# Joins between projections: last output chunks and first next chunks taken stream by stream, residual products moved to VectorE

## The diff under test

In the four joins of two streams, the last output chunks (j 6 and 7 of a feed-forward layer, chunks 2 and 3 of attn_out0) are multiplied for the latents first and then for the context, as matmuls of 256 columns in place of 512, and the latents' chain of norms runs while TensorE multiplies the context's part. The first two chunks of the next projection are taken in the same way, all tiles of the latents and then all of the context, with the context's sums and factors between the latents' products. The products x·y go from GpSimd to VectorE (`meet`), scaled y is no longer written by ScalarE but the scale is applied by VectorE with the norm factor, and ScalarE writes `h_hi` alone, while VectorE recomputes the value for `h_lo`. The first chunks of the attention input projection become the keys and values (`IN_ORDER`), and the heads' norms shift accordingly. Two modulation chunks move from the "wide" work to a batch before the second layer, and the wide work no longer stands at the last up chunk of a half (`UP_STEPS`).

```diff
-        BATCH = {"start": (0, 8), "norm0.1": (24, 8), "norm1.0": (32, 6), "mix1a": (38, 10), "mix1b": (48, 10)}
-        WIDE_AT = 58
+        BATCH = {"start": (0, 8), "norm0.1": (24, 8), "norm1.0": (32, 8), "mix1a": (40, 10), "mix1b": (50, 10)}
+        WIDE_AT = 60
...
+        UP_STEPS = list(range(FFN_UP - 1)) + list(range(FFN_CH, FFN_CH + FFN_UP - 1))
         def wide_after(name, at):
-            first, steps = {"ffn0a": (58, list(range(11)) + list(range(19, 30))),
-                            "ffn0b": (80, list(range(11)) + list(range(19, 30))),
-                            "ffn1a": (102, list(range(10)) + list(range(19, 27)))}.get(name, (0, []))
+            first, steps = {"ffn0a": (60, UP_STEPS), "ffn0b": (80, UP_STEPS), "ffn1a": (100, UP_STEPS)}.get(name, (0, []))
...
+        IN_ORDER = (4, 6, 3, 0, 1, 5, 2, 7, 8, 9)
+        in_at = IN_ORDER.index
         for l in range(DEPTH):
             n = T1 if l == DEPTH - 1 else T2
-            ITEMS[f"in{l}"] = [tt(0, 1, n=n)] * 3 + [tt(0, n=T2) + [("V", 128, 128, (0, 1, 2, 3))], tt(0, 1, n=T2),
-                               tt(0, n=T2) + [("V", 128, 128, (0, 1, 2, 3))],
-                               [("V", 0, 256, (0, 1)), ("V", 0, 256, (2, 3))]] + [tt(0, 1, n=n)] * 3
+            by_columns = [tt(0, 1, n=n)] * 3 + [tt(0, n=T2) + [("V", 128, 128, (0, 1, 2, 3))], tt(0, 1, n=T2),
+                                                tt(0, n=T2) + [("V", 128, 128, (0, 1, 2, 3))],
+                                                [("V", 0, 256, (0, 2)), ("V", 0, 256, (1, 3))]] + [tt(0, 1, n=n)] * 3
+            ITEMS[f"in{l}"] = [by_columns[c] for c in IN_ORDER]
...
+        split_from = lambda name: {"attn_out0": 4, "attn_out1": KT}.get(name, 6)
+        streams = lambda name: (0,) if name == "attn_out1" else (0, 1)
+        OUT_PARTS = {name: [(j, streams(name)) for j in range(split_from(name))] +
+                     [(j, (x,)) for x in (0, 1) for j in range(split_from(name), KT)] for name in JOIN}
+        tokens = lambda ss: slice(T1 * ss[0], T1 * ss[-1] + T1)
+        chain_bank = lambda x: (psum[4 + 2 * x], psum[5 + 2 * x])
...
+                sum_a, sum_c = joint_of(name)[0], joint_of(name)[2]
+                added = [(k, x) for x in streams(name) for k in range(KT)]
+                prior = [None]
+                def add():
+                    k, x = added.pop(0)
+                    cols = tokens((x,))
+                    pool.wait_ge(*W("scaled", (k, x)))
+                    pool.tensor_tensor(X[:, k, cols], X[:, k, cols], Y[:, k, cols], ALU.add).then_inc(*T("x_added", (k, x)))
+                for j, ss in OUT_PARTS[name]:
+                    if j in (0, KT - 1):
                         continue
-                    pool.wait_ge(*W("summed", j - 1))
-                    sq_a, sq_c = joint_of(name)[3 + j % 2], joint_of(name)[5 + j % 2]
-                    pool.tensor_tensor(prod[:, 0:n], X[:, j, 0:n], Y[:, j, 0:n], ALU.mult).then_inc(*T("pool_step"))
-                    pool.tensor_tensor(sum_a[:, 0:n], sum_a[:, 0:n], sq_a[:, 0:n], ALU.add)
-                    pool.tensor_tensor(sum_c[:, 0:n], sum_c[:, 0:n], sq_c[:, 0:n], ALU.add)
-                    pool.wait_ge(sem("pool_step"), log.count["pool_step"])
-                    pool.tensor_tensor(sum_b[:, 0:n], sum_b[:, 0:n], prod[:, 0:n], ALU.add).then_inc(*T("summed", j))
-                for k in range(KT):
-                    pool.wait_ge(*W("scaled", k))
-                    pool.tensor_tensor(X[:, k, 0:n], X[:, k, 0:n], Y[:, k, 0:n], ALU.add).then_inc(*T("x_added", k))
+                    if ss == (1,) and j == KT - 2:
+                        add()
+                        add()
+                    sq_a, sq_c, cols = joint_of(name)[3 + j % 2], joint_of(name)[5 + j % 2], tokens(ss)
+                    pool.wait_ge(*W("made", (j, ss)))
+                    if prior[0]:
+                        pool.wait_ge(*W("summed", prior[0]))
+                    pool.tensor_tensor(sum_a[:, cols], sum_a[:, cols], sq_a[:, cols], ALU.add)
+                    pool.tensor_tensor(sum_c[:, cols], sum_c[:, cols], sq_c[:, cols], ALU.add).then_inc(*T("summed", (j, ss)))
+                    prior[0] = (j, ss)
+                while added:
+                    add()
...
+                def most(self, x):
+                    pe.wait_ge(*W("summed", part_of(self.name, KT - 2, (x,)), at=self.post))
+                    pe.wait_ge(*W("dotted", part_of(self.name, KT - 2, (x,)), at=self.post))
+                    for o in chain_bank(x):
+                        pe.matmul(o[:, 0:4], zeroc[0:1, 0:1].broadcast_to([1, P]), ones[0:1, 0:4], start=True, stop=False,
+                                  skip_group_check=True)
+                    for q in range(3):
+                        self.sums(x, q, self.tiles[q])
+                def last(self, x):
+                    unit = part_of(self.name, KT - 1, (x,))
+                    pe.wait_ge(*W("made", unit, at=self.post))
+                    self.sums(x, 0, self.tiles[4]).then_inc(*T("product", ("squares", x), stage_of=self.post))
+                    pe.wait_ge(*W("dotted", unit, at=self.post))
+                    self.sums(x, 1, self.tiles[8])
+                    self.sums(x, 2, self.tiles[6]).then_inc(*T("product", ("sums", x), stage_of=self.post))
+                def factor(self, x, which):
+                    inv, o = (inv4, chain_bank(x)[0]) if which == "y" else (invx, chain_bank(x)[1])
+                    pe.wait_ge(*W("inverse", (which, x), at=self.post))
+                    for t in range(2):
+                        mm = pe.matmul(o[:, P * t:P * t + P], inv[:, 2 * x + t:2 * x + t + 1].broadcast_to([P, P]), ident, start=True, stop=True)
+                    mm.then_inc(*T("product", ("factor " + which, x), stage_of=self.post))
...
+            def first_two(name, product, marks):
+                before = BEFORE[name]
+                join, norm, ss = Join(before), JOIN[before][1], streams(before)
+                later = {2: lambda: join.most(1), 3: lambda: join.last(1), 6: lambda: join.factor(1, "y"), 8: lambda: join.factor(1, "x")}
+                sem_, key, at = y_key(before, 5, (ss[-1],))
+                pe.wait_ge(*W(sem_, key, at=at))
+                pe.wait_ge(*raw_done((name, 0)))
+                for x in ss:
+                    lag = 0 if x else LAG
+                    for k in range(KT + lag):
+                        if k < KT:
+                            pe.wait_ge(*W("h_ready", (k, x), at=norm))
+                            marks(0, x, k, product(0, x, k))
+                        if x == 0 and k == lag:
+                            sem_, key, at = y_key(before, KT - 1, (ss[-1],))
+                            pe.wait_ge(*W(sem_, key, at=at))
+                            pe.wait_ge(*raw_done((name, 1)))
+                        if k >= lag:
+                            marks(1, x, k - lag, product(1, x, k - lag))
+                        if x == 0 and len(ss) == 2 and k in later:
+                            later[k]()
...
+            def by_streams(name):
+                join = Join(name)
+                for x in (0, 1):
+                    for c in (2, 3):
+                        if x == 0:
+                            pe.wait_ge(*raw_done((name, c)))
+                        hi, lo = w3(w_hi[pair_of((name, c))], KT), w3(w_lo[pair_of((name, c))], KT)
+                        for n, it in enumerate(ITEMS[name][c]):
+                            b = bank_of(name, c, n)
+                            if x:
+                                pe.wait_ge(*W("evac_v", (c, n, 0)))
+                            else:
+                                bank_ready(b)
+                            o, cut, tok = psum[b][:, tokens((x,))], slice(it[1], it[1] + P), tokens((x,))
+                            for k in range(KT):
+                                pe.matmul(o, hi[:, k, cut], h_hi[:, k, tok], start=(k == 0), stop=False)
+                                pe.matmul(o, hi[:, k, cut], h_lo[:, k, tok], start=False, stop=False)
+                                mm = pe.matmul(o, lo[:, k, cut], h_hi[:, k, tok], start=False, stop=(k == KT - 1))
+                                if (x, c, n, k) == (1, 2, 1, 3):
+                                    join.last(0)
+                                if (x, c, n, k) == (1, 3, 1, 2):
+                                    join.factor(0, "x")
+                            mm.then_inc(*T("product", (c, n, x)))
+                            if (x, c, n) == (0, 3, 1):
+                                join.most(0)
+                            if (x, c, n) == (1, 2, 1):
+                                join.factor(0, "y")
...
+                    if joins:
+                        join = Join(name)
+                        for j, x in ((6, 0), (7, 0), (6, 1), (7, 1)):
+                            c = FFN_UP + j
+                            if x == 0:
+                                pe.wait_ge(*raw_done((name, first + c)))
```

(198 more changed lines are left out.)

299 lines of the change are left out of this document (144 added, 155 removed).

## The program it belongs to

```python
def rms_norm(x, g):
    return x * lax.rsqrt(jnp.mean(x * x, axis=-1, keepdims=True) + EPS) * g
def swiglu(u, wi, wo):
    g, up = jnp.split(u @ wi, 2, axis=-1)
    return (jax.nn.silu(g) * up) @ wo
def hybrid_layer(h, hc, c, c_ctx, w_ada, b_ada, g, w_in, qk_g, rpb, conv_w, w_o, ffn_wi, ffn_wo, cos, sin, rows, last):
    m = (jax.nn.silu(c) @ w_ada + b_ada).reshape(c.shape[0], 1, N_MOD, D_MODEL)
    mc = (jax.nn.silu(c_ctx) @ w_ada + b_ada).reshape(1, 1, N_MOD, D_MODEL)
    def pre(t, mm, i, gi):
        return rms_norm(t, g[gi]) * (1 + mm[:, :, i + 1]) + mm[:, :, i]
    def post(t, y, mm, i, gi, wres):
        return t + wres * mm[:, :, i + 2] * rms_norm(y, g[gi])
    h = post(h, swiglu(pre(h, m, 0, 0), ffn_wi[0], ffn_wo[0]), m, 0, 1, 0.5)
    hc = post(hc, swiglu(pre(hc, mc, 0, 0), ffn_wi[0], ffn_wo[0]), mc, 0, 1, 0.5)
    u, uc = pre(h, m, 3, 2), pre(hc, mc, 3, 2)
    if last:
        kv_c = split_kv(uc @ w_in[:, Q_W:Q_W + KV_W], qk_g[1])
    else:
        oc, kv_c = context_mix(uc @ w_in, qk_g, conv_w)
        hc = post(hc, oc @ w_o, mc, 3, 3, 1.0)
    o = latent_mix(u @ w_in, kv_c, cos, sin, qk_g, rpb, conv_w, rows)
    h = post(h, o @ w_o, m, 3, 3, 1.0)
    h = post(h, swiglu(pre(h, m, 6, 4), ffn_wi[1], ffn_wo[1]), m, 6, 5, 0.5)
    if not last:
        hc = post(hc, swiglu(pre(hc, mc, 6, 4), ffn_wi[1], ffn_wo[1]), mc, 6, 5, 0.5)
    return h, hc
```

## Baseline

| what | value |
|---|---|
| time, median of 3 runs | 3218.39 us (3216.83 to 3224.6) |
| profiled execution, its time and span | 3222.41 us, span 3220.6 us |
| PE busy | 2983.9 us (93%) |
| PEld busy | 2504.2 us (78%) |
| DVE busy | 1836.3 us (57%) |
| ACT busy | 1300.5 us (40%) |
| POOL busy | 244.9 us (8%) |
| mean granted TensorE clock | 0.933 of full speed |
| chain that ended last, by engine | PE 82%, DVE 7%, ACT 5%, POOL 2%, DMA 2%, issue 2% |

### One profiled run, no edit

The page is one execution under the profiler, slowest core; times in us unless marked ns, Lnnn a source line. Parts: engine busy times, 40 slices in busy tenths (PEclk is TensorE's granted clock), DMA queues, the critical chain, the costliest instruction groups (busy, mean ns, idle before and its releaser), DMA issues.

```text
span 3220.6 us, 39357 instructions
## 1 busy us (share of the span) xinstructions
PE 2983.9 (93%) x16386; PEld 2504.2 (78%) x16386; DVE 1836.3 (57%) x2553; ACT 1300.5 (40%) x1709; POOL 244.9 (8%) x227
## 2 busy tenths in 40 slices
PE   7989999999899999999989887999989999898798
PEld 6767887887788877878778656878777888796798
DVE  3246996457489754756642444746647464435454
ACT  3224774344367634212252355222252223425433
POOL 0000000000000000000050115000040001402100
PEclk8778999999899998999989987999989999799899
DMA  7355997446199852433422100534424433321352
GB/s 285 144 197 221 357 356 266 171 170 269 77 348 365 313 185 96 183 140 145 172 92 86 53 27 27 196 137 157 156 73 183 150 144 137 109 88 46 106 193 82
DMA packets 77905, 539.71 MB, mean 168 GB/s; under 512 B 8752, under 2 KB 9008, under 8 KB 18720
## 3 DMA queue, kind: packets, MB, share of 16 engines
q1 hardware_dynamic: 76016, 529.87, 43.9%
q0 software_dynamic: 1712, 7.33, 0.8%
HBM read 536.12 MB, written 1.05 MB: 167 GB/s over the span
## 4 chain that ended last, share of the span: by engine, by line
PE 82%; DVE 7%; ACT 5%; POOL 2%; DMA 2%; issue 2%; SPq 0%; ACTq 0%; DVEq 0%; POOLq 0%
PE bank L879 13%; PE bank L1119 9%; PE bank L1120 8%; PE bank L1121 8%; PE bank L1059 4%; PE bank L1060 4%; PE bank L1061 4%; PE bank L1175 4%; PE bank L1176 4%; PE bank L1177 4%; PE bank L1076 2%; PE bank L1077 2%; PE bank L1078 2%; DMA raw<-in_w_mods 2%; DVE w_lo L1855 2%
## 5 line engine op out<-in xcount | busy, mean ns | idle before, releaser
L1855 DVE TENSOR_TENSOR w_lo<-raw,w_hi 128x2048 fp32r<-128x2048 f32 (+1 forms) x404 | 883.5, 2188 | 318.0 <-ACT w_hi L1431 315.8
L1431 ACT ACTIVATE w_hi<-raw 128x2048 fp32r<-128x2048 f32 (+1 forms) x404 | 738.2, 1828 | 591.4 <-PE bank L1177 288.7
L1119 PE MATMUL bank<-h_hi,w_hi 128*128 128x512 f32 (+1 forms) x1408 | 519.6, 369 | 25.8 <-DVE w_lo L1855 11.7
L1120 PE MATMUL bank<-h_lo,w_hi 128*128 128x512 f32 (+1 forms) x1408 | 517.4, 367 | 0.0
L1121 PE MATMUL bank<-h_hi,w_lo 128*128 128x512 f32 (+1 forms) x1408 | 516.9, 367 | 0.0
L1119 PEld LDWEIGHTS bank<-h_hi,w_hi 128*128 128x128 f32 x1408 | 270.3, 192 | 71.9 <-issue 13.7
L1121 PEld LDWEIGHTS bank<-h_hi,w_lo 128*128 128x128 f32 x1408 | 270.4, 192 | 42.6
L1120 PEld LDWEIGHTS bank<-h_lo,w_hi 128*128 128x128 f32 x1408 | 270.8, 192 | 41.4
L1914 DVE CUSTOM_DVE_ANT_0 bank<-raw,raw 128x1024 f32<-128x1024 f32 x248 | 295.9, 1256 | 0.0
L1175 PE MATMUL bank<-act_hi,w_hi 128*128 128x512 f32 (+1 forms) x704 | 260.4, 370 | 29.7 <-DVE mod_lat L1924 14.6
L879 PE MATMUL bank<-h_hi,w_hi 128*128 128x256 f32 (+1 forms) x768 | 253.9, 331 | 35.1 <-DVE h_lo L1979 14.5
(11 more groups left out here) (438 smaller groups left out, 4526.8 us busy)
## 6 DMA issues: line engine op xcount, KB each, us to landing
raw<-in_w_experts SPq DMA_DIRECT2D x192, 1024.0 KB, 7.0
raw<-in_w_ffn_in SPq DMA_DIRECT2D x88, 1024.0 KB, 4.8
raw<-in_w_wide SPq DMA_DIRECT2D x62, 1024.0 KB, 6.9
raw<-in_w_mods SPq DMA_DIRECT2D x58, 1024.0 KB, 4.9
raw<-in_w_ffn_out SPq DMA_DIRECT2D x64, 704.0 KB, 4.2
raw<-in_w_c_in SPq DMA_DIRECT2D x20, 1024.0 KB, 4.8
raw<-in_w_a_in SPq DMA_DIRECT2D x12, 1024.0 KB, 6.1
raw<-in_w_b_in SPq DMA_DIRECT2D x12, 1024.0 KB, 6.9
```

The lines of the kernel that those rows point to most:

```text
L1119: pe.matmul(o, hi[:, f, :], h_hi[:, k, 0:n], start=(k == 0), stop=False)
L1120: pe.matmul(o, hi[:, f, :], h_lo[:, k, 0:n], start=False, stop=False)
L1431: act.activation(w_hi[pair_of(k)][:, 0:size], raw_of(k)[:, 0:size], ACT.Copy).then_inc(sem("hi_ready"), 1)
L1855: dve.tensor_tensor(w_lo[pair_of(k)][:, 0:size], raw_of(k)[:, 0:size], w_hi[pair_of(k)][:, 0:size].bitcast(F32), ALU.subtract).then_inc(*r ...
```

## Expected

The prediction took TensorE to bound the kernel, standing nearly still in each join. Its terms summed as 3218 - 60 - 5 - 28 + 8 + 3 = 3136 us, range 3108 to 3165 us.

## Measured

The kernel now needs 0.82% less time.

The changed kernel takes 3192.76 us (median of 4 runs, 3190.7 to 3195.26), the kernel before 3218.09 us beside it; the ratio is 0.9918 with a 95% interval of 0.99 to 0.9935. That is 25 us less, where 82 us less were forecast (3136 us, range 3108 to 3165 us).

A forecast was written before the change was run, and what follows sets the result against it.

The forecast's parts named there:

- 15 us saved in each two-stream join: Four two-stream joins: latents' chain beside 66 context matmuls, context's chain beside the next projection's latents; 60 us saved in all.
- VectorE at 1.3 us a tile: In the joins: VectorE's order for a one-stream tile, three operations of some 0.42 us, counted at about 1.3 us.
- 11 us left: In a join: about 11 us of loss should stay after the change, where one two-stream join lost about 26 us.
- the smaller term of the forecast: Ahead of the down chunks: moving wide work off the last up chunk removes waits, about 28 us.
- the 27.2 us of waiting for GpSimd: Over five joins before the change: GpSimd's tail, 27.2 us, taken as part of the joins' loss.
- The wide work, forecast 28 us: Last up chunk: moving the wide work off removes waits ahead of the down chunks, 14.6 + 14.3 us.
- The one-stream join, forecast 5 us less: In the one-stream join: the change saves about 5 us.
- Splitting the matmuls: 582 matmuls of 512 columns become twice as many of 256, at 0.118 against 0.222 us: 8 us cost.
- the 3 us for two more modulation chunks in a batch: In a modulation batch: two more chunks cost about 3 us.
- The way to the other side: In the joins: VectorE starves TensorE as before, split matmuls at half clock add 146 us: 3339 us; slower 0.03.

## Review

### Why the prediction was wrong: the joins gave nothing

The forecast was 3136 us; the change measured 3192.76 us against 3218.09 us, a ratio of 0.9918 (0.99 to 0.9935).

**Main cause.** The 25 us come from the modulation work that left the last up chunk of each feed-forward half: with that part alone in the kernel before, it took 3182.75 us against 3220.44 us, and the two feed-forward stretches concerned fell from 243.8 and 244.0 to 224.6 us each, as in the whole change. The same stretch of the feed-forward layer ffn1a, which had no such work at its last up chunks, takes 224.6 us before and after. The stream-by-stream joins gave nothing: the four stretches with a two-stream join take 706.6 us after and 694.3 us before.

**The step that failed: 15 us saved in each two-stream join, 60 us in all.** The prediction took the loss of a join as a sum of work per engine: the latents' chain beside the context's products, the context's chain beside the latents' products, VectorE at 1.3 us a tile, 11 us left. Measured, the four joins grew by 12 us. So the direction, faster, came from the smaller term of the forecast; the larger one went the other way. The chain's standstill did shrink as said; in the join behind the feed-forward layer ffn0b 21.84 us of it became 15.48 us that hold the context's products too. Two costs of order, which the sum did not hold, took more than that back:

- *The third chunk's weights.* In the old order the next projection's first chunk ended three tiles ahead of the second, so its buffer came free early, and 3.65 us passed ahead of the third chunk of a feed-forward layer. In the new order both chunks end with the context's last tile, both buffers come free together, and the split of the third chunk stands in the open: from TensorE's one product to the next pass 4.62 us in each attention input and 8.26 us in two feed-forward layers, where VectorE does 5 us of modulation work ahead of the split. The prediction followed the first two chunks and stopped ahead of the third. With that split left out, the four joins took 687.5 us, 19.1 us less than in the whole change.
- *The context's sums in the latents' path.* They stand on TensorE behind the latents' tiles 2 and 3, and ScalarE's root, which needs them, stands between the latents' tiles. So ScalarE idled 7.42 us in one join, with later tiles of the latents behind it. With only the sums moved ahead by two tiles, into time in which TensorE waited anyway, the four joins took 684.9 us, 21.7 us less, and the kernel 3160.3 us.

With both relieved the joins took 665.1 us and the kernel 3145.29 us: in the sum over the joins the two losses add.

A loss before was also read too evenly: the 27.2 us of waiting for GpSimd were 10.8 and 10.6 us in the two joins behind attention and 1.9 us in each of the three behind a feed-forward layer. In the two-stream join behind attention that wait fell to 3.6 us, and its stretch still grew by 1.3 us.

**What stays open.** Forecast for the four joins was 694 - 60 us, and 8 us for the split matmuls that stand in them, so 642 us; with both losses relieved 23 us of that are still missing. In the join behind ffn0b two stretches then lose 6.1 and 9.6 us, where 11 us was forecast for a whole join: the context's 66 products beside the latents' chain take 13.99 us, and the first 66 products of the next projection 17.53 us, where 66 at 0.120 us take 7.9 us.

In the second of these TensorE counts as busy throughout, at a clock of 0.61, the level of 1.2 GHz for most of it. By the rows the clock is the smaller part of that loss. With the sums alone moved, the same matmuls ran at 0.78 and took 15.51 us. With both relieved VectorE finished the latents' eight tiles of `h_lo` from 2340.85 to 2355.13 us, over 14.3 us: a weight split of 2.29 us stands among them, and tiles in a row come every 1.48 us, in place of the 1.3 us that were counted. The last but one was ready at 2354.47 us, so with 12 products of 0.120 us behind it the stretch could have ended at about 2355.9 us at full clock, in place of 2358.52 us: about 2.6 us less, an estimate from these rows. Why the clock fell was not tried. It fell right behind a wait of 1.75 us for the first tile, and ahead of the one-column sums: products of 256 columns take 0.40 to 0.41 us each from 2341.19 us on, in place of 0.28 us, and the sums begin at 2342.37 us.

**The wide work, forecast 28 us: right in kind, too small.** It measured 38.6 us. The recorded waits are 28.9 us, but each was followed by products at a lower clock: in ffn0a's first half the 5.15 us after the wait ran at 0.70, so that wait and products together took 68.58 us and take 59.84 us now.

```profile
1397.70:1404.85 7.15, 0.01 (x2) 0.04 (x1) 6.38 (x13) 3.01 (x4) 0.00 (x0) 0.74 0.12 51
1404.85:1410.00 5.15, 5.15 (x16) 4.12 (x17) 2.12 (x2) 0.00 (x0) 0.00 (x0) 0.70 0.89 328
1410.00:1466.28 56.28, 56.28 (x249) 46.61 (x249) 16.90 (x14) 10.21 (x7) 0.00 (x0) 1.00 0.35 125
sum 68.58, PE 61.44 PEld 50.77 DVE 25.39 ACT 13.22 POOL 0.00; mean PE 20.48 PEld 16.92 DVE 8.46 ACT 4.41 POOL 0.00
```

These are windows of the kernel before (stretch, length, busy time by engine, PEclk): the wait with TensorE idle, the products right behind it at 0.70, and the rest at full speed.

**The one-stream join, forecast 5 us less, measured 6.4 us less** (115.5 to 109.1 us): right. GpSimd's products had been its tail; TensorE's wait for GpSimd in this join fell from 10.6 to 3.4 us. No run has this part of the change alone.

**The costs.** Splitting the matmuls was forecast at 8 us, and that fits: from start to start a matmul of 256 columns takes 0.120 us in the first chunks after and one of 512 columns 0.227 us before, so 582 x 0.013 = 8 us at full clock, an estimate by pace. (The forecast's 0.118 and 0.222 us came from counts that include matmuls which only reach into the window; their difference is the same.) No row shows the 3 us for two more modulation chunks in a batch. TensorE's waits for the modulation weights went from 8.7 to 12.1 us, but the first stretch, in which the batch lies, varies by 18 us.

**The way to the other side** (VectorE starves TensorE as long as before, all split products at half clock, 3339 us) came by half. The joins do lose as much as before, in large part by the order told above; but the products did not all run at half clock: it was 0.63 in one stretch of a join and 1.00 in the next.

### What to carry to other kernels

When work is cut so that one half's chain hides behind the other half's products, write down the program order of every engine across the join and look at each wait in it: a small operation of the second half, put between the first half's tiles, holds back all that stands behind it on its engine. Follow the weight buffers one chunk past the part that is rearranged: ending two chunks together frees two buffers together, and the next split has nothing to hide behind. Where one part of a change removes a plain wait and another rearranges a stage, time the parts alone; here the small part carried the whole gain.

### What the runs showed of the hardware

A wait of about 7 us on TensorE cost more than its length: the products behind it ran at a granted clock of 0.70 for 5.15 us, and four such waits of 28.9 us together were worth 38.6 us. A stretch with PE busy for 17.52 of 17.53 us ran at 0.61, so a full busy row does not mean full speed.
